# Transformer block on eight cores: the last down product in two column halves, with eight spare weight panels and later stores of tile 2

**Trace summary.** How to read it: one execution, slowest core, us unless ns; L and a number is a source line. 1 busy time by engine, 2 the same in 40 slices (tenths; PEclk the granted TensorE clock), 3 DMA queues, 4 the chain that set the end, 5 groups by cost and what they waited for, 6 DMA issues and landing times.

```text
span 1825.0 us, 30917 instructions; the slowest of 8 cores (1815.5 to 1825.0 us)
## 1 busy us (share of the span) xinstructions
PE 1755.5 (96%) x9712; PEld 878.1 (48%) x9712; DVE 1057.5 (58%) x1977; ACT 731.6 (40%) x1571; POOL 238.7 (13%) x456
## 2 busy tenths in 40 slices
PE   6999999999999999999999998999999999999996
PEld 2444544444644444444555544554454555554442
DVE  1135456556555676555667676765566776547345
ACT  1114333344432332252544454435246655543332
POOL 2111111111111111111111101111110110011110
PEclk9999999999999999999999999999999999999998
DMA  9999998999789899999877966978995565459994
GB/s 161 172 168 160 194 166 139 162 190 168 129 137 152 133 167 190 157 190 174 131 130 131 151 112 124 184 137 172 179 153 93 93 106 93 81 111 187 173 177 92
DMA packets 85596, 270.08 MB, mean 148 GB/s; under 512 B 9408, under 2 KB 12480, under 8 KB 85440
## 3 DMA queue, kind: packets, MB, share of 16 engines
q0 software_dynamic: 67056, 234.45, 78.5%
q1 hardware_dynamic: 18384, 33.64, 5.8%
HBM read 485.70 MB, written 16.78 MB: 275 GB/s over the span
## 4 chain that ended last, share of the span: by engine, by line
PE 86%; DMA 5%; DVE 4%; issue 2%; ACT 2%; DVEq 0%; ACTq 0%; POOLq 0%; SPq 0%
PE pb L589 38%; PE scr L589 35%; DMA ring<-wpk 4%; PE pb L720 3%; PE scr L702 2%; PE scr L668 2%; PE pb L747 2%; PE pb L668 1%; PE pb L742 1%; PE scr L641 1%; DMA KT<-spill 1%; PE scr L704 1%; DVE bm L1142 1%; ACT P L897 0%; DVE tb L993 0%
## 5 line engine op out<-in xcount | busy, mean ns | idle before, releaser
L589 PE MATMUL pb<-xb,ring 128*128 128x512 bf16 x2528 | 589.6, 381 | 10.6 <-DMA ring<-wpk 3.8
L589 PE MATMUL scr<-xb,ring 128*128 128x512 bf16 x2144 | 496.5, 383 | 24.9 <-POOL kmT L1301 13.8
L1287 POOL DMA_DIRECT2D ring<-wpk x440 | 232.8, 530 | 1530.2 <-PE pb L589 555.3
L589 PEld LDWEIGHTS pb<-xb,ring 128*128 128x128 bf16 x2528 | 240.9, 98 | 282.2 <-issue 19.4
L589 PEld LDWEIGHTS scr<-xb,ring 128*128 128x128 bf16 x2144 | 207.8, 99 | 272.1 <-issue 40.4
L589 PE MATMUL pb<-hF,ring 128*128 128x512 bf16 x804 | 181.5, 379 | 0.0
L589 PE MATMUL scr<-hF,ring 128*128 128x512 bf16 x796 | 179.1, 379 | 0.9 <-DVE hF L1230 0.9
L847 ACT ACTIVATE tb<-xf 128x512 f32<-128x512 f32 x80 | 50.4, 630 | 235.9 <-DVE xf L1031 201.9
L589 PEld LDWEIGHTS scr<-hF,ring 128*128 128x128 bf16 x796 | 76.7, 98 | 89.4 <-issue 2.8
L589 PEld LDWEIGHTS pb<-hF,ring 128*128 128x128 bf16 x804 | 76.9, 98 | 86.5
L894 ACT ACTIVATE P<-scr,bias 128x256 bf16<-128x256 f32 (+1 forms) x240 | 89.4, 481 | 60.8 <-DVE bias L1164 54.9
(11 more groups left out here) (146 smaller groups left out, 1838.7 us busy)
## 6 DMA issues: line engine op xcount, KB each, us to landing
ring<-wpk POOLq DMA_DIRECT2D x440, 512.0 KB, 9.7
spill<-xf SPq DMA_DIRECT2D x32, 256.0 KB, 10.2
xf<-xT SPq DMA_DIRECT2D x3, 2048.0 KB, 28.7
hF<-spill SPq DMA_DIRECT2D x24, 256.0 KB, 9.7
outT<-xf SPq DMA_DIRECT2D x24, 256.0 KB, 9.8
xb<-xT POOLq DMA_DIRECT2D x3, 1024.0 KB, 14.0
xf<-xT SPq DMA_DIRECT2D x8, 256.0 KB, 8.4
KT<-spill SPq DMA_DIRECT2D x8, 256.0 KB, 8.9
```

The costliest lines, as they stand in the source:

```text
L589: ins = e.matmul(pbk[b][:, :], lhsT=w[:, c0:c0 + 128], rhs=rhs(i), start=(opens and i == 0), stop=(closes and i == last), skip_group_check ...
L1287: e.dma_start(out=ring[slot][:], in_=src).then_inc(*landed("slot%d" % slot, gi))
```

**Timings so far.**

| | before |
|---|---|
| time, median of 3 runs (lowest to highest) | 1824.03 us (1823.46 to 1825.83) |
| the profiled execution: its own time, its span | 1826.5 us, 1825.0 us |
| spans of the eight cores | 1815.5 to 1825.0 us |
| busy: PE, PEld, DVE, ACT, POOL | 96%, 48%, 58%, 40%, 13% |
| chain that ended last | PE 86%, DMA 5%, DVE 4%, issue 2%, ACT 2% |
| weight panels: issues, to landing (median) | 440, 9.7 us |
| stores: issues, KB each, to landing (median) | 24, 256.0, 9.8 us |

**Computes.**

```python
def swiglu(x, w_up, w_down):
    gate, up = jnp.split(x @ w_up, 2, axis=-1)
    return (jax.nn.silu(gate) * up) @ w_down

x = layer_norm(ALPHA * x + 0.5 * swiglu(x, ffn1_w_up, ffn1_w_down), ln1_g, ln1_b)
mix = hybrid_mixer(x, ...)          # block attention, convolution, gates
x = layer_norm(ALPHA * x + mix, ln2_g, ln2_b)
x = layer_norm(ALPHA * x + 0.5 * swiglu(x, ffn2_w_up, ffn2_w_down), ln3_g, ln3_b)
```

**Modification.** The down product of the last tile (units D of tile 3, layer 2) becomes units F, each of 256 columns: half 0 of chunks 0 to 4, then half 1 of chunk n-5 and half 0 of chunk n in turn, then half 1 of chunks 5 to 7. Each half has its own sums, statistics and rows (FM, FX), and its own stores. FM of half 0 stands after the second of the last six units; its FX of chunks 0 to 2 stand between the units that follow, those of chunks 3 to 7 behind the last unit. For half 1 the sums over partitions take chunk 7's residual and squares as separate matmuls. The first eight down panels get slots in VV, the value buffer of the attention, which is no longer read after the last attention row. SyncE waits for the last weight panel before it stores tile 2's rows. In the diff final_down and final_sums are TensorE's, final_scale and final_rows ScalarE's, final_resid, final_stats and final_apply VectorE's, feed is GpSimd's, and the last lines are SyncE's.

```diff
+NTAIL = 8
+LEAD = 5
+TH = T // 2
...
-    units = stage_ffn(3, 2)
+    units = stage_ffn(3, 2)[:2 * NJ]
...
     out += with_norm(last, 2, 2, 32, 2)
-    out += [("LM", 3, 2), ("LR", 3, 2)] + [(k, 3, 2, c) for c in range(8) for k in ("LX", "LF")]
-    return out
+    def final(n, half):
+        return [("F", n, part, half) for part in range(2)]
+
+    for n in range(LEAD):
+        out += final(n, 0)
+    for n in range(LEAD, 8):
+        out += final(n - LEAD, 1) + final(n, 0)
+    rest = [x for n in range(8 - LEAD, 8) for x in final(n, 1)]
+    for i, x in enumerate(rest):
+        if i == 2:
+            out.append(("FM", 0))
+        if 3 <= i:
+            out += [("FX", 0, c) for c in range(8) if c + 3 == i]
+        out.append(x)
+    out += [("FX", 0, c) for c in range(len(rest) - 3, 8)]
+    return out + [("FM", 1)] + [("FX", 1, c) for c in range(8)]
...
+    if _key[0:2] == ("D2", 3) and _key[2] < NTAIL:
+        PANEL_SLOT.append(("tail", _key[2]))
+    else:
+        PANEL_SLOT.append(("slot", len(RING_USE) % NSLOT))
+        RING_USE.append(_gi)
...
+        def panel_at(gi):
+            where, i = PANEL_SLOT[gi]
+            if where == "slot":
+                return ring[i][:]
+            return VV[:].rearrange("p a h b -> p (a h b)")[:, i * 2048:(i + 1) * 2048]
...
+            def final_down(n, part, half):
...
+                if (n, half) == (0, 0):
+                    e.wait_ge(*at("hid", 3, 2, 10 + 8 * part))
+                group(unit, b, lambda k: hF[:, 11 * part + k, cols(half)], first, part == 0, part == 1, TH)
+
+            def final_sums(half):
...
+                for m in range(2):
...
+                    ins = e.matmul(pbk[b][:, 0:TH], lhsT=onesf[:], rhs=rest[m][0], start=True, stop=(half == 0), skip_group_check=(half == 1))
+                    if half == 1:
+                        e.wait_ge(*at(*own[m][1]))
+                        ins = e.matmul(pbk[b][:, 0:TH], lhsT=onesf[:], rhs=own[m][0], start=False, stop=True, skip_group_check=True)
...
+            def final_scale(half):
+                a1, a2 = late[:, cols(half)], late[:, T:2 * T][:, cols(half)]
+                e.wait_ge(*at("mm", "FM", half, 0))
+                e.activation(out=a1, in_=pbk[bank_of["FM", half, 0]][:, 0:TH], func=AF.Square).then_inc(*sig("msq", "F", half))
+                e.wait_ge(*at("lnd", "F", half))
+                e.activation(out=a2, in_=a2, func=AF.Ln, bias=epst[:, 0:1], scale=1.0).then_inc(*sig("rstd", "F", half, 0))
+                e.wait_ge(*at("rstd", "F", half, 0))
+                e.activation(out=a2, in_=a2, func=AF.Exp, scale=-0.5).then_inc(*sig("rstd", "F", half, 1))
+
+            def final_rows(half, c):
...
+                e.wait_ge(*at("xhat", "F", half, c))
+                e.activation(out=x, in_=x, func=AF.Identity, bias=vec[:, b0 + c:b0 + c + 1],
+                             scale=vec[:, g0 + c:g0 + c + 1]).then_inc(*sig("xfn", "F", half, c))
...
+            def final_resid(n, half):
...
+                e.scalar_tensor_tensor(out=x, in0=pbk[bank_of["F", n, 1, half]][:, 0:TH], scalar=0.5 * C_FFN if tanh_form(3, 2, NJ - 1) else C_FFN,
+                                       in1=x, op0=ALU.mult, op1=ALU.add).then_inc(*sig("resid", "F", n, half))
+                if (n, half) != (7, 1) and n > 0:
...
+                        e.tensor_tensor(out=a1, in0=a1, in1=x, op=ALU.add).then_inc(*sig("acc", "F", half, n, 0))
+                if n > 1:
+                    final_add_square(half, n - 1)
+                if (n, half) == (7, 0):
+                    final_add_square(half, 7)
...
+            def final_stats(half):
+                a1, a2 = late[:, cols(half)], late[:, T:2 * T][:, cols(half)]
+                e.wait_ge(*at("msq", "F", half))
+                if half == 1:
+                    final_centre(half, 0)
+                    final_centre(half, 1)
+                e.wait_ge(*at("mm", "FM", half, 1))
+                e.tensor_tensor(out=a2, in0=pbk[bank_of["FM", half, 1]][:, 0:TH], in1=a1, op=ALU.subtract).then_inc(*sig("lnd", "F", half))
+                for c in range(2 if half == 1 else 0, 4):
+                    final_centre(half, c)
+
+            def final_apply(half, c):
+                x = xfc(3, 2, c)[:, cols(half)]
+                if c > 3:
+                    final_centre(half, c)
+                e.wait_ge(*at("xc", "F", half, c))
+                if c == 0:
+                    e.wait_ge(*at("rstd", "F", half, 1))
+                e.tensor_tensor(out=x, in0=x, in1=late[:, T:2 * T][:, cols(half)], op=ALU.mult).then_inc(*sig("xhat", "F", half, c))
...
             def feed(gi):
-                slot = gi % NSLOT
-                if gi >= NSLOT:
-                    e.wait_ge(*at(*panel_freed[gi - NSLOT]))
+                where, slot = PANEL_SLOT[gi]
+                if where == "tail":
+                    if slot == 0:
+                        e.wait_ge(*at("mm", "PV", 3, 7, 3))
+                elif RING_NO[gi] >= NSLOT:
+                    e.wait_ge(*at(*panel_freed[RING_USE[RING_NO[gi] - NSLOT]]))
...
-            for t in (2, 3):
+            e.wait_ge(*at("%s%d" % PANEL_SLOT[-1], len(PANEL_FEED) - 1))
+            for c in range(8):
+                store_row(2, c)
+            for half in range(2):
+                s0 = 3 * T + TH * half
                 for c in range(8):
-                    store_row(t, c)
+                    e.wait_ge(*at("xfn", "F", half, c))
+                    e.dma_start(out=oTv[:, c, s0:s0 + TH], in_=xfc(3, 2, c)[:, cols(half)]).then_inc(*landed("st%d" % c, 3, half))
```

More of the change, by code:

```diff
@@ L69, in blocks_of @@
         return "D%d" % w, range(n * 22 + 11 * part, n * 22 + 11 * part + 11)
+    if kind == "F":
+        _, n, part, half = unit
+        return "D2", range(n * 22 + 11 * part, n * 22 + 11 * part + 11)
     if kind in ("K", "Q", "W"):
@@ L87, in panel_key @@
     late = unit[0] == "D" and unit[1:3] == (2, 2) and unit[3] >= 8 - HELD
-    return stage, unit[1], blocks[i] // 16, late
+    return stage, 3 if unit[0] == "F" else unit[1], blocks[i] // 16, late
 def pack_weights(inp):
@@ L400 @@
         PANEL_END[PANEL_NO[_key]] = (_u, _i)
+PANEL_SLOT = []
+RING_USE = []
+for _gi, _key in enumerate(PANEL_FEED):
+    if _key[0:2] == ("D2", 3) and _key[2] < NTAIL:
[3 more added lines that the diff above has]
+        RING_USE.append(_gi)
+RING_NO = {gi: r for r, gi in enumerate(RING_USE)}
 class Signals:
@@ L430 @@
            "halo_out", "tapa", "tap", "co", "sga", "gy", "mrg", "setup", "cons", "lntab", "xca", "xcd", "xfl", "vecl", "identl", "tril", "pastl"] + \
-          ["xbl%d" % t for t in range(1, NT)] + ["xq%d" % c for c in range(8)] + ["slot%d" % i for i in range(NSLOT)] + \
+          ["xbl%d" % t for t in range(1, NT)] + ["xq%d" % c for c in range(8)] + ["slot%d" % i for i in range(NSLOT)] + ["tail%d" % i for i in range(NTAIL)] + \
           ["spw%d" % c for c in range(8)] + ["rl%d" % c for c in range(8)] + ["st%d" % c for c in range(8)]
@@ L509, in scores_at, with cols @@
             return scr[:, o + k0:o + k0 + n]
+        def panel_at(gi):
[3 more added lines that the diff above has]
+            return VV[:].rearrange("p a h b -> p (a h b)")[:, i * 2048:(i + 1) * 2048]
+        def cols(half):
+            return slice(TH * half, TH * half + TH)
         def kt(h):
@@ L576, in weight, with group @@
                 elif here["panel"] != gi:
-                    e.wait_ge(*at("slot%d" % (gi % NSLOT), gi))
+                    e.wait_ge(*at("%s%d" % PANEL_SLOT[gi], gi))
                     here["panel"] = gi
-                return gi, ring[gi % NSLOT], (blk % 16) * 128
-            def group(unit, b, rhs, first=None, opens=True, closes=True):
+                return gi, panel_at(gi), (blk % 16) * 128
+            def group(unit, b, rhs, first=None, opens=True, closes=True, width=T):
                 _, blocks = blocks_of(unit)
@@ L588, in group @@
                         first(i)
-                    ins = e.matmul(pbk[b][:, :], lhsT=w[:, c0:c0 + 128], rhs=rhs(i), start=(opens and i == 0), stop=(closes and i == last),
+                    ins = e.matmul(pbk[b][:, 0:width], lhsT=w[:, c0:c0 + 128], rhs=rhs(i), start=(opens and i == 0), stop=(closes and i == last),
                                    skip_group_check=not (opens and closes))
@@ L633, in down, with first @@
                 group(unit, b, lambda k: hF[:, 11 * part + k, :], first, part == 0, part == 1)
+            def final_down(n, part, half):
+                unit = ("F", n, part, half)
+                if part == 0:
+                    b, before = any_bank(unit, ("resid", "F", n, half))
+                    open_bank(before)
+                else:
+                    b = bank_of[unit] = bank_of["F", n, 0, half]
+                def first(k):
+                    if (n, half) == (0, 0) and part == 1 and k >= 8:
+                        e.wait_ge(*at("hid", 3, 2, 11 + k))
+                if (n, half) == (0, 0):
```

(88 more changed lines are left out.)

**Outcome.** New time over old: 0.9981, so close to no change.

| | before | with the change |
|---|---|---|
| time, median of 20 runs each | 1825.9 us | 1821.91 us |
| ratio to before, 95% interval | | 0.9981, [0.9974, 0.9988] |
| the profiled execution: its own time, its span | 1826.5, 1825.0 us | 1820.69, 1819.2 us |
| spans of the eight cores | 1815.5 to 1825.0 us | 1813.0 to 1819.2 us |
| from the first matmul of the last down product to the end, median of the cores | 57.06 us | 53.87 us |

The medians hold some disturbed executions; the ratio leaves them out. 0.19% of 1825.9 us is 3.5 us, with the interval 2.2 to 4.7 us. The last four lines are medians over the eight cores of the profiled execution, read from TensorE's timeline on each core.

The account below looks back on a forecast made before the run. TensorE bounds the last feed-forward stage, followed by an 18.9 us tail. The tail loses 2.8 us, TensorE gains 1.45, so 1.3 us stay: 1822.7 us, range 1819.6 to 1825.8, within 0.2% at 0.72.

Parts of the forecast that it names:

- TensorE's price: Last feed-forward stage on TensorE: 1.45 us added, moving the last down matmul from 1806.13 to 1807.6 us.
- the order of the work: Tail, VectorE and ScalarE: the first half's chunks 3 to 7 stand ahead of the second half's statistics, 3.9 us.
- the forecast tail: From the last down matmul to the end: 16.1 us, 2.8 less than the 18.9 us before.
- 0.45 us for twice as many matmuls: Last down product: 176 matmuls of 512 columns, 216 ns each, become 352 of 256 at 109 ns each.
- 1.0 us for the first half's sums: TensorE, ahead of the last two chunks: about half of the 1.97 us of four full-width passes.
- residual, accumulation, what is left of the first half on VectorE: Start of the tail: residual and accumulation 0.9 us, then the first half's chunks 3 to 7, 3.9 us.
- last row of the first half, square of the second mean: Tail, ScalarE: last row of the five first-half chunks and the mean's square, together 1.0 us.
- eight multiplies, four centres: Second half's chunks in the tail: four multiplies 1.5 us, then four centre and multiply pairs 3.5 us.
- the 0.44 us of a measured 256-wide operation: VectorE in the tail: at this price a centre and multiply pair takes about 0.87 us instead of 1.40.
- a panel land every 2.7 us: Down weights: 0.52 MB panels at 196 GB/s, so the eight spare panels should be there in time.
- The five leading half chunks: Start of the last down product: five half chunks read 6.9 weight panels in 12 us.
- The strongest way to slower: Spare panels only begin landing when up products end; five chunks take 18.6 us, not 12: 1829.5 us; slower: 0.08.

**Why the change gains 3.5 us, and where the prediction missed.**

**The cause.** The last down product now runs in halves of 256 columns, and the first half is normalised while TensorE still multiplies the second. The tail behind the last down matmul fell from 18.91 to 14.41 us (median of eight cores), TensorE paid 1.30 us for it, and the stage is 3.2 us shorter; timed over many runs, the kernel went to 0.9981 of before, [0.9974, 0.9988], 3.5 us of 1825.9. With the chunks made whole again and all else of the change kept, the kernel took 1.0004 of before, [0.9995, 1.0013], and the stage was the old one, 57.06 us. With everything kept but the stores of tile 2 put back to where they were, it took 1.0003, [0.9992, 1.0013]: the tail stayed short (14.08 us), but TensorE waited for weights and the down product took 42.34 us. The halves make the gain, and the later stores are what lets TensorE keep pace in them.

**The direction and the range held.** Forecast were 1822.7 us (1.3 us less than the 1824.03 then known), 1819.6 to 1825.8, most likely within 0.2%; measured were 1821.91 us and 0.19%. That 0.19% still lies within 0.2% is by a hair: the gain was 2.7 times the forecast one. Of the stage the forecast took off 1.35 us (2.8 from the tail less 1.45 added to TensorE), and 3.2 came off: the tail was 1.7 us shorter than forecast and TensorE's price 0.15 us smaller. The time came that near by luck in part, as two misses pulled in opposite ways: the order of the work was misread, which made the forecast tail 2.3 us too long, and a wait and a lower clock that were not forecast took 0.85 us of that back. Both are told below.

**TensorE's price was right.** Forecast were 0.45 us for twice as many matmuls and 1.0 us for the first half's sums among them, 1.45 us; measured 1.30 (39.45 - 38.15). The matmuls went at 109.2 ns instead of half of 215.8, which makes 352 x 1.3 ns = 0.46 us. The rest, 0.84 us, goes to the four passes of the first half's sums, which take 0.87 us from start to start on the slowest core. The Trainium skill, "TensorE: Matmul & The Clock Gate", section "Wait — 56ns, not 53.3ns?", states a fixed cost of about 2.5 ns for each matmul at full clock; 176 more of them are 0.44 us, an estimate by that page with which the trace agrees.

**The tail's length missed, and the failed step is the order of the work.** The prediction, and the description of the change ahead of it, let half 1 of chunks 5 to 7 (six units) stand last, with the first half's chunks 3 to 7 behind them. The diff says otherwise: with `LEAD = 5` the last units are `range(8 - LEAD, 8)`, chunks 3 to 7, ten units. The first half's sums stand after the second of ten, and only chunk 7 is left for the end of the list. On VectorE, which runs a little behind, chunk 6 and chunk 7 were left when the last down matmul ended. Against the trace of the slowest core, in us from the last down matmul:

| step of the tail | forecast | measured |
|---|---|---|
| residual, accumulation, what is left of the first half on VectorE | 4.8 | 2.44 |
| last row of the first half, square of the second mean | 1.0 | 1.32 |
| two centres and the variance | 1.2 | 1.63 |
| logarithm and exponential | 1.1 | 1.12 |
| eight multiplies, four centres | 5.0 | 4.97 |
| last row | 0.55 | 0.70 |
| last store | 2.5 | 2.2 |
| sum | 16.1 | 14.4 |

The first line is the miss. The kernel changed to the order that the prediction had counted (sums after the sixth of ten units, five chunks behind the last) had a tail of 15.87 us, close to the forecast 16.1. So the prices were good and the order was wrong. Its price is 15.87 - 14.41 = 1.5 us against the change. Against the change with two idle banks for the second half's sums, which has no wait for a bank either and keeps the full clock in these sums (both are told below), it is 15.87 - 13.56 = 2.3 us. The half-width operations were priced well because the prediction took the 0.44 us of a measured 256-wide operation and did not halve the full-width one: 512 elements took 0.69 us on VectorE and 256 took 0.42. A line through these two points, an estimate, has 0.15 us fixed and 1.05 ns an element. The Trainium skill, "VectorE: DVE Perf Modes", section "The TRN2 errata — SBUF-src ops pay a fixed extra latency per instruction", names a measured fixed term of about 150 cycles, 0.16 us by its 0.96 GHz; the trace agrees. Halving an operation therefore saves 39% of it, not 50%, and what follows the first half on VectorE (mean, variance, logarithm, exponential, eight chunks, store of the second) still takes 12 of the 14.4 us.

**A wait that the prediction did not have, and a lower clock behind it.** Lines two and three of the table are 0.75 us over. Six of the banks that TensorE writes its results to go round in turn, and counted from the first half's mean the second's is the seventh request, so it takes the same bank and waits until chunk 7 of the first half is centred: TensorE stood 2.17 us, and its granted clock fell to the lower of its two levels in the passes that followed, on all eight cores. With two idle banks for these sums (one execution) the tail was 13.56 us, 0.85 less, and the clock stayed at 1.00 in them. It was not 2.17 less, since ScalarE in any case does the first half's last row ahead of the square of the second mean. With tile 2's stores put back TensorE stood the same 2.17 us, but on four cores the clock stayed at 1.00 through these passes, and the tails there were 13.83 to 13.95 us: so about 0.35 of the 0.85 us is the wait for the bank (13.9 against 13.56), and about 0.5 goes with the lower clock (14.41 against 13.9).

**The weights came in time, with less room than counted.** The prediction let a panel land every 2.7 us, from 196 GB/s in a stretch that had stores in it too. With the change the last twelve panels were issued from 1741.9 us on (slowest core) and landed from 1748.6 to 1782.4, 3.1 us apart. The five leading half chunks need the eighth of the twelve at 1776.0 (four half chunks of 2.40 us and 8 matmuls behind 1765.5), and it had landed at 1771.2: a margin of 4.8 us, where 2.7 us a panel from the same first landing would have left 8.5. The later stores keep it; of them the prediction said only that they end before the tail. Put back, they share the transfers with the panels, which landed 3.5 us apart on core 7 of that run, and the down product grows by 2.9 us (2.0 to 5.6 over the cores). The Trainium skill, "DMA: Bandwidth & Descriptors", section "Queues, rings and completion order", states that each DMA engine takes its queues in turn, packet by packet; by that a store issued then takes turns with the panels even though it is in no hurry. The waits for panels with the stores put back fit this, though no run here shows the turns themselves. The strongest way to slower that the prediction named was panels that only begin to land when the up products end, so that the leading chunks take 6.6 us longer. They did not begin that late. But with the stores beside them they did come too late for the doubled pace, at a price of 2.9 us; it is the later stores that kept this off.

Left open: what the spare panels alone are worth. The change without them was not tried. The panels of five half chunks, 6.9 of them, would fill the ring's seven slots until the second half has read the first of them, with no slot for the next panel, so the lead would have had to change as well.

**What to carry to other kernels.**

A tail behind the last matmul is shortened by splitting the last product along the columns, so that one half is normalised under the other's matmuls. What is left of the tail is the chain of the last half, of which each operation keeps its fixed part, behind whatever each engine still has queued of the first half; that has to be counted by the order in which each engine meets the units. Count the list by evaluating its ranges for the real constants, and follow buffers that go round in turn up to the last user: the new order can make a sum wait for a bank though its data are there. And a split that reads the weights of its first half at twice the pace can move the limit to the transfers, so it is worth trying to hold back whatever can wait (here the stores of an earlier tile, which cost 2.9 us of the down product when they were not held back).

**What the hardware showed that was not expected.**

With the change TensorE stood still for 2.17 us behind its last down matmul. Its granted clock then fell to the lower of its two levels, 1.2 of 2.4 GHz, 2.3 to 3.6 us behind that matmul and so within the eight passes of the second half's sums, on every core. Broadly, the earlier it fell, the longer the tail: on core 3, with 0.55 from the first pass on, 15.58 us; on core 2, where only the last pair of passes went slowly, 14.14. Core 3 of the change, by stretch (the clock stands third from the end of each line):

```profile
1800.00:1802.00 2.00, 0.00 (x0) 0.00 (x0) 1.79 (x6) 1.50 (x3) 0.00 (x0) 1.00 0.18 61
1802.00:1804.00 2.00, 1.90 (x5) 1.56 (x6) 0.37 (x1) 0.60 (x1) 0.00 (x0) 0.55 0.22 75
1804.00:1806.00 2.00, 1.75 (x5) 0.84 (x3) 0.90 (x3) 0.39 (x1) 0.00 (x0) 0.59 0.18 60
```

There a pair of passes is listed with 1.06 us, and with 0.59 at full clock. The stand alone does not settle it. With tile 2's stores put back TensorE stood the same 2.17 us, and on four of the eight cores the clock stayed at 1.00 through all eight passes, as here on core 1:

```profile
1808.00:1810.00 2.00, 1.76 (x8) 1.44 (x8) 0.50 (x2) 0.98 (x2) 0.00 (x0) 1.00 0.25 85
```

These four tails lay between 13.83 and 13.95 us, the other four between 14.22 and 15.01. With the sums in idle banks the longest stand before a pass was 0.96 us, the clock stayed at 1.00 in the sums on all eight cores, and all eight tails lay within 0.11 us of each other, against 1.4 us with the change. In the kernel before, a stand of 1.88 us ahead of the sums left the clock at 1.00 through them as well, on all eight cores. What decides between the cores after the same stand stays open.
